# GpSimd's first 18 value gathers, placed two beside each of nine weight tiles

**Profile.** One profiled execution on the slowest core, in us unless ns is written; L12 is line 12 of the kernel. 1 busy time (PEld: TensorE's weight loads), 2 busy tenths in 40 slices (PEclk: granted clock), 3 DMA queues, 4 the chain that ended last, 5 costly groups with the idle time before them and its releaser, 6 DMA issues.

```text
span 3364.0 us, 40491 instructions
## 1 busy us (share of the span) xinstructions
PE 3211.4 (95%) x14740; PEld 2635.9 (78%) x14740; DVE 1965.2 (58%) x3363; ACT 1027.3 (31%) x1427; POOL 1852.8 (55%) x1430
## 2 busy tenths in 40 slices
PE   6999899999999998899999999999997999999998
PEld 5677687888888877478878888888886877887786
DVE  3521315995100000855648997888885677887788
ACT  2432222333322221410102333444453222332222
POOL 3034334655544432676474332776776788888871
PEclk9999899999999999999999999999998999999999
DMA  6268678777777875599689998999999999999995
GB/s 237 98 210 275 217 240 303 244 238 243 241 244 239 251 244 214 155 353 345 255 326 354 310 325 292 372 392 394 393 394 408 361 334 328 347 359 341 344 346 181
DMA packets 322538, 988.38 MB, mean 294 GB/s; under 512 B 46896, under 2 KB 80176, under 8 KB 310960
## 3 DMA queue, kind: packets, MB, share of 16 engines
q1 hardware_dynamic: 226960, 708.80, 60.2%
q0 software_dynamic: 91264, 272.96, 22.4%
q10 hardware_dynamic: 4128, 4.19, 0.4%
HBM read 737.28 MB, written 248.51 MB: 293 GB/s over the span
## 4 chain that ended last, share of the span: by engine, by line
PE 50%; POOL 20%; issue 20%; DVE 6%; DMA 3%; another core or an unknown queue 1%; DVEq 1%; SPq 0%; ACT 0%; POOLq 0%; ACTq 0%
PE ps L1297 15%; PE ps L1299 15%; PE ps L1298 15%; POOL value L849 7%; POOL v_row L866 7%; POOL w_lo L815 4%; PE ps L1602 3%; DVE acc L954 2%; POOL u_lo L815 1%; DMA v_row<-in_v_rows,row_i 1%; DMA pair<-pair_dram 1%; DMA pair_dram<-w_lo 0%; DMA act_in<-act_dram 0%; DMA lo_dram<-u_lo 0%
## 5 line engine op out<-in xcount | busy, mean ns | idle before, releaser
L1297 PE MATMUL ps<-xt_hi,w_hi 128*128 128x512 f32 (+1 forms) x2424 | 989.4, 408 | 31.2 <-issue 19.3
L866 POOL DMA_INDIRECT v_row<-in_v_rows,row_i x512 | 663.4, 1296 | 510.6 <-DVE acc L954 389.1
L1298 PE MATMUL ps<-xt_lo,w_hi 128*128 128x512 f32 (+1 forms) x2424 | 941.1, 388 | 0.0
L954 DVE SCALAR_TENSOR_TENSOR acc<-v_row,share,acc 128x1024 f32<-128x1024 f32 x512 | 657.9, 1285 | 299.3 <-DMA v_row<-in_v_rows,row_i 225.0
L1299 PE MATMUL ps<-xt_hi,u_lo 128*128 128x512 f32 x2048 | 801.5, 391 | 0.0
L849 POOL DMA_INDIRECT value<-act_dram,value_i x512 | 643.7, 1257 | 229.0 <-issue 155.7
L815 POOL TENSOR_TENSOR u_lo<-u_raw,w_hi 128x512 fp32r<-128x512 f32 x256 | 360.0, 1429 | 344.9 <-ACT w_hi L698 337.9
L1297 PEld LDWEIGHTS ps<-xt_hi,w_hi 128*128 128x128 f32 x2424 | 460.5, 190 | 110.0 <-issue 22.0
L1298 PEld LDWEIGHTS ps<-xt_lo,w_hi 128*128 128x128 f32 x2424 | 460.5, 190 | 71.4 <-issue 0.2
L1299 PEld LDWEIGHTS ps<-xt_hi,u_lo 128*128 128x128 f32 x2048 | 385.5, 188 | 82.1
L717 ACT ACTIVATE act_t<-ps 128x512 f32<-128x512 f32 x256 | 153.1, 598 | 968.9 <-PE ps L1299 874.8
(11 more groups left out here) (220 smaller groups left out, 4117.5 us busy)
## 6 DMA issues: line engine op xcount, KB each, us to landing
u_raw<-in_u_t SPq DMA_DIRECT2D x256, 512.0 KB
pair<-pair_dram SPq DMA_DIRECT2D x69, 1024.0 KB
lo_dram<-u_lo SPq DMA_DIRECT2D x128, 512.0 KB, 5.3
act_dram<-act_t SPq DMA_DIRECT2D x256, 256.0 KB
u_lo<-lo_dram SPq DMA_DIRECT2D x128, 512.0 KB
u_raw<-in_v_rows SPq DMA_DIRECT2D x128, 512.0 KB
w_raw<-in_weights SPq DMA_DIRECT2D x69, 512.0 KB, 5.1
pair_dram<-w_hi SPq DMA_DIRECT2D x69, 512.0 KB, 5.7
```

Of the source, the lines that this page charges most:

```text
L866: pool.indirect_dma_start(out=v_row[:, i % ROWS_DEEP, :], out_offset=None, in_=v_rows, in_offset=bass.IndirectOffsetOnAxis(ap=row_i[:, tt, ...
L954: dve.scalar_tensor_tensor(out=there, in0=v_row[:, i % ROWS_DEEP, :], scalar=share[:, tt, k:k + 1], in1=there, op0=ALU.mult, op1=ALU.add). ...
L1297: pe.matmul(where, lh, rh, start=first, stop=False)
L1298: pe.matmul(where, lh, rl, start=False, stop=False)
```

**Old kernel.**

- median of 3 runs: 3379.34 us (3376.19 to 3380.81)
- the profiled execution's own time: 3365.84 us
- its span in the trace: 3364.0 us
- TensorE matmul busy: 3211.4 us (95%)
- VectorE busy: 1965.2 us (58%)
- ScalarE busy: 1027.3 us (31%)
- GpSimd busy: 1852.8 us (55%)
- value gathers on GpSimd, 512: 643.7 us, mean 1257 ns
- row gathers on GpSimd, 512: 663.4 us, mean 1296 ns

**Computes.**

```python
def peer_chunk(xc):                                   # per token: 8 heads x 16 chosen experts
    qh = (xc @ w_q).reshape(C, PEER_HEADS, 2, PEER_KEY_DIM)
    sc = jnp.einsum('chpd,hpnd->chpn', qh, keys)
    ...                                               # two top-16 lists, then the top 16 of their sums
    gate = jax.nn.softmax(fs, axis=-1)
    act = jax.nn.gelu(jnp.einsum('cd,chkd->chk', xc, u[eidx]), approximate=False)
    return jnp.einsum('chk,chkd->cd', gate * act, v[eidx])
```

**Modification.** The first 18 value gathers are no longer issued in one run behind tile 9 of the sample. Two are issued as soon as tile 0 is done, two as soon as tile 1 is done, and so on to tile 8. GpSimd then waits for tile 9 as before, and goes on with the two loads of the accumulator and the row gathers. Number, order and content of the gathers stay.

```diff
             pool.wait_ge(row_i_made, NT)
+            for j in range(FIRST_VALUES // 2):
+                pool.wait_ge(w_used, made(STREAM + j))
+                for _ in range(2):
+                    fetch_value()
             pool.wait_ge(w_used, made(STREAM + V_TILE - 1))
-            for _ in range(FIRST_VALUES):
-                fetch_value()
             pool.wait_ge(resid_stored, 16 * NT)
             for tt in range(2):
                 fetch_acc(tt)
```

**Effect.** Faster: a run takes 0.61% less time than it did.

The kernel takes 3358.16 us (median of 18 runs, 3337.21 to 3376.20); the kernel before, run beside it, 3379.47 us (18 runs, 3368.85 to 3396.38). The ratio is 0.9939, with a 95% interval of 0.9925 to 0.9952: 21.3 us less by the medians, 16 to 25 us by the interval. The profiled execution of after took 3350.08 us, its span is 3348.3 us.

The account below looks back on a forecast made before the run. TensorE was taken to set the time, standing still at the beginning of the sample's attention. Of 15.8 us lost, 2 us were left for loads and rows: 3379.3 - 13.8, about 3365.5 us, range 3360 to 3376.

Parts of the forecast that it names:

- The main cause: At the beginning of the sample's attention, GpSimd's burst of 18 value gathers holds up the signals; 15.8 us are lost.
- the size: Sample's attention, first score matmuls to first transposes: 15.8 us lost against the prompt's stretch, less 2 us, so 13.8 us gained.
- The 2 us: Attention's beginning: left of the 15.8 us for accumulator loads and first four rows, starting about 1324 and falling there about 10 us.
- Burst, not data: Attention's beginning: the gather burst, not the wait for its data, holds signals up; first rows are needed only later than 1350.
- Gathers are free beside a weight tile: Sample's weight tiles: gathers seem to cost nothing; four ran from 1318 to 1324 with TensorE busy 6.00 of 6.00 us.
- the strongest counter-case: Gathers hold up TensorE anywhere: 15.8 us return beside the nine tiles, 5 us of late pairs, about 3384 us; slower 0.06.
- Later stages move along: Stages behind the sample's attention start on TensorE's progress and move along with it; no separate size given.

**Why the prediction was half right.**

It forecast 3365.5 us, within 3360 to 3376, and faster. It was faster, but by 21.3 us in place of 13.8, and 3358.16 us lies under the range.

The main cause was named rightly, and the runs showed it: a run of indirect gathers on GpSimd held up what the other engines get from TensorE. In before, 18 gathers of 128 values each went out one behind the other while the sample's attention began, with eight row and value gathers behind them, and in that time what ScalarE and VectorE wait for from TensorE came late. The stretch from the first score matmuls to the first transposes of probabilities took 29.75 us before and 14.22 us after. With the rows fetched early, and 18 gathers that nobody needed issued in the old place, it took 26.40 us again, and the kernel 3372.88 us; with 36 plain DMAs of the same tiny size there, 13.00 us and 3354.76 us.

**The step that failed: the size.** The prediction took the gain from one pair of stretches of a single trace, the sample's against the prompt's (29.75 less 13.93, so 15.8 us), kept 2 us of it back for the four rows and values that still fall on the attention's beginning, and put the rest of the attention at nothing. The 2 us were not needed in full: the loads began at 1318.23 us, earlier than the 1324 us it reckoned with, and after's stretch is 0.3 us longer than the prompt's. The rest of the attention, to the next weight tile, became 1.3 us shorter. About half of that lies in the eight matmuls behind the first transposes, 4.84 us in before and 4.13 us in after; TensorE had stood idle longer ahead of them in before, and over the 22.15 us from those transposes on its granted clock, a mix of its two levels, was 0.90 in before and 0.94 in after. So the attention gained 16.9 us in place of 13.8.

The greater part of the miss stays open. The traced execution of before was a good one, 3365.84 us, 13.6 us under its median, while that of after lay 8.1 us under its own. The two traced executions differ by 15.8 us, and that this is also the prediction's figure for the lost time is luck, as the terms behind it are others; the medians differ by 21.3 us. No trace shows where in a median execution the other 5.5 us lie. A longer stall in such executions would fit, but the record speaks against it: the two kernels with a run of gathers put back were traced in executions 12.5 and 9.4 us over their medians, and their stretches were 26.40 and 26.81 us, no longer than in before. Executions also differ in stages that the change doesn't touch: in the trace with 18 plain DMAs TensorE was busy for 16.75 of 32.00 us from 1530 to 1562 us, where after's trace has 32.00. Whether the 5.5 us lie in such stages was not tested. The range, which ended 19.5 us under the median before, allowed for too little beyond the one trace.

**Burst, not data.** The prediction said that the burst held the signals up, and that late data did not, since the first rows were wanted only after 1350 us. That is true of before alone, where the stall made them wanted so late. With the stall gone VectorE takes its first row at 1340.43 us. With the run taken away but the rows left about as late as before (the first row gather 17.6 us into the attention, 19.5 us in before), TensorE waited 8.89 us for probabilities, and the attention took 10.5 us more than after. The change gained in full because it shortened both: as GpSimd runs in order, moving the gathers also brought the first row forward from 1343.56 to 1319.68 us. The prediction saw the earlier rows only as a cost, so that they were needed, and came, was luck.

**Gathers are free beside a weight tile.** Right for two per tile: TensorE was busy for 46.00 of 46.00 us with all 18 beside it. Read from four gathers, though, it said too much: all 18 in one run beside the tiles cost 7.5 us there, and 14 on end 1.3 to 1.9 us. So the strongest counter-case, that gathers hold TensorE up wherever they stand, was half true; the pacing of two per tile kept it from happening.

**Later stages move along.** The prediction let all stages behind the attention move along with it. That is right to within 2.0 us in the trace: from the next weight tile on to the end, after gave back that much of the 16.9 us that the attention gained.

**What to carry to other kernels.**

When an engine waits for something the profile doesn't name, look at what GpSimd issues in that stretch, and try the same number of plain DMAs in its place: that tells the form of the DMA from its traffic in one run. In this kernel indirect gathers belong spread out, two beside each weight tile, rather than in one run, and above all not where engines hand small results to each other. And when a stall goes, ask what it had hidden: work queued behind it on the same engine may be the next limit, as the rows would have been here had they stayed late.

**What the runs showed of the hardware.**

- Eighteen indirect gathers issued back to back, one every 1.25 us, delay what the other engines get from TensorE. The first eight or so do little harm: with the 18 in one run beside the weight tiles, begun at 1282.61 us, ScalarE's copy at 1292.72 us was still in time, and the next, due at 1298.2, came at 1308.37. In two kernels it ended about 3.5 us after the last gather: beside the tiles the last was issued by 1305.0, and with 18 gathers of consecutive values at the attention's beginning by 1345.06, and the waiting engine moved at 1308.37 and 1348.60. In before eight more gathers followed the run, and VectorE moved at 1350.74 us, while they still went out. After itself has eight gathers on end at the attention's beginning, four rows and four values, and loses little: 14.22 us, where kernels with only plain DMAs there take 13.00.
- The number of gathers alone doesn't make a run harmful. In a later stage, from 1491.60 us on, the kernel with 18 plain DMAs issues 48 row and value gathers on end, and TensorE stands idle beside them only from about 1537 us, in gaps of up to 1.5 us for which the profile has no releaser. They went out one every 1.48 us up to 1530 us, and one every 1.30 us from there. In after's trace 24 gathers on end from 1529.07 us, one every 1.49 us, do no harm. Whether the pace decides was not tested. The first line is the kernel with 18 plain DMAs, the second is after; the columns are length, busy us of PE, PEld, DVE, ACT and POOL, granted clock, DMA share and GB/s:

```profile
1530.00:1562.00 32.00, 16.75 (x50) 9.95 (x48) 13.28 (x14) 0.72 (x2) 21.76 (x22) 0.68 0.78 258
1530.00:1562.00 32.00, 32.00 (x142) 26.49 (x142) 17.59 (x19) 2.00 (x4) 25.30 (x23) 1.00 0.97 364
```

- At the attention's beginning it is not DMA traffic: in before the DMA engines moved at most 2 GB/s from 1332 to 1343 us, in the middle of the stall. It is not the addresses either (26.40 us scattered, 26.81 us consecutive). What TensorE and the gathers share was not found.
- TensorE's rows need not show such a stall where it is. In before its transposes of v are recorded from 1332.73 us for 0.60 us (the line below), but VectorE copies their result at 1350.74 us, having waited 21.56 us. With 18 gathers put back at the attention's beginning, TensorE's rows show part of the stall: two idle times of 2.76 and 1.72 us without a releaser ahead of the same transposes, and then 5.1 us from their recorded end to VectorE's copy. The Trainium skill, in "Perfetto Trace Analysis", section "Tensor Engine Instruction (MATMUL, LD_WEIGHTS)", says that the end in the profile is estimated from the instruction's size, and that the semaphore's update comes later; the trace of before agrees, by 17.4 us. The time is to be read from the engine that receives.

```profile
1332.73 0.60 PE L1450 MATMUL ps<-ident,v_t 128*128 128x128 f32 x4
```

- The Trainium skill, in "SBUF — State Buffer", section "Who interferes with whom", has the sentence "DMA never contends with a compute engine." The section is about SBUF's ports, and no run here shows that the gathers and TensorE meet there. Taken as a rule that no DMA slows an engine down, the sentence fails here: 18 gathers lengthened the stretch by 12 to 13 us against after, and the measurement decides; 36 plain DMAs from the same queue did not, so for them the trace agrees.
